# Paired heads: two banks for the weighed values, four in the ring for scores, projections and output rows

## The diff under test

The number of banks in the ring becomes four, the transposes move to the two banks behind them, and the weighed values get the last two. Even units use one of these, odd units the other, and the first weighing of a unit waits for the fold of the unit two before it. The lists of steps stay as they are.

```diff
--- before.py
+++ after.py
@@ -1424,7 +1424,7 @@
     ("final", 5), ("final", 6), ("final", 7),
 ]
 RATES = [s for s in FINAL if s[0] == "rate"]
-RING = 5
+RING = 4
 EARLY = [("q_up", 0, 0), ("k_up", 0), ("q_up", 0, 1), ("k_up", 1)]
 USERS = ("k_up", "q_up", "v_up", "score", "out", "own")
 TURNERS = ("turn", "v_turn")
@@ -1490,7 +1490,7 @@
         junk = prob[:, 0, 2:4, :].rearrange("p t c -> p (t c)")
 
         bank = keep["bank"][4:8] + keep["bank"][0:4]
-        ring_ps, turn_ps, o_ps = bank[0:RING], bank[5:7], bank[7]
+        ring_ps, turn_ps, o_ps = bank[0:RING], bank[4:6], bank[6:8]
 
         table_loaded = sem("table_loaded")
         q_loaded, kv_loaded, o_loaded = sem("q_loaded"), sem("kv_loaded"), sem("o_loaded")
@@ -1711,7 +1711,7 @@
                         rows = slice(hd * B_V, (hd + 1) * B_V)
 
                         act.wait_ge(o_done, N + 1)
-                        act.activation(o_low[0:B_V, :], o_ps[B_V:2 * B_V, :], ACT.Copy).then_inc(o_copied, 1)
+                        act.activation(o_low[0:B_V, :], o_ps[s[1] % 2][B_V:2 * B_V, :], ACT.Copy).then_inc(o_copied, 1)
                     elif s[0] == "y":
                         N = unit(p, s[1])
                         hd, b = UNITS[s[1] % 4]
@@ -1798,7 +1798,7 @@
                         rows = slice(hd * B_V, (hd + 1) * B_V)
                         dve.wait_ge(o_copied, N + 1)
 
-                        dve.tensor_tensor(y[rows, b, :], o_ps[0:B_V, :], o_low[0:B_V, :], ALU.add).then_inc(o_taken, 1)
+                        dve.tensor_tensor(y[rows, b, :], o_ps[s[1] % 2][0:B_V, :], o_low[0:B_V, :], ALU.add).then_inc(o_taken, 1)
                         if by_vector(p, s[1]):
                             dve.wait_ge(o_taken, N + 1)
                             if s[1] == 2:
@@ -1922,11 +1922,11 @@
                         hd, b = UNITS[u % 4]
 
                         pe.wait_ge(turn_taken, turning(p, ("turn", u, kb))[0] + 1)
-                        if kb == 0 and not (first and u == 0):
-                            pe.wait_ge(o_taken, N)
+                        if kb == 0 and not (first and u < 2):
+                            pe.wait_ge(o_taken, N - 1)
                         for part in (HI, LO):
 
-                            ins = pe.matmul(o_ps[:, :], v[:, b, kb, hd, :], pT[part][:, kb % 2, :],
+                            ins = pe.matmul(o_ps[u % 2][:, :], v[:, b, kb, hd, :], pT[part][:, kb % 2, :],
                                             start=(kb == 0 and part == HI), stop=(kb == 3 and part == LO))
                         if kb == 3:
                             ins.then_inc(o_done, 1)
```

## The program it belongs to

```python
def blockwise_attention(q, k, v):          # q, k: 96 wide, v: 64 wide
    ...
    def one_block(qblk):
        s = jnp.einsum('bqhd,bkhd->bhqk', qblk, k).astype(jnp.float32) * scale
        p = jax.nn.softmax(s, axis=-1).astype(v.dtype)
        return jnp.einsum('bhqk,bkhd->bqhd', p, v)

def mla_mixer(h, w_in, q_norm_g, w_q_up, kv_norm_g, w_kv_up, w_out):
    ...
    q = (rms_norm(c_q, q_norm_g) @ w_q_up).reshape(B, S, B_HEADS, B_NOPE + B_ROPE)
    kv = (rms_norm(c_kv, kv_norm_g) @ w_kv_up).reshape(B, S, B_HEADS, B_NOPE + B_V)
    ...
    o = blockwise_attention(qf, kf, kv[..., B_NOPE:])
    y = o.reshape(B, S, B_BRANCH) * jax.nn.silu(gate)
    return y @ w_out
```

## The kernel as it stood

| | |
|---|---|
| median of 3 runs | 1795.48 us |
| the profiled execution | 1794.99 us, span 1793.2 us |
| busy over the span: TensorE, weight loads | 1726.0 us (96%), 1454.9 us |
| busy over the span: VectorE, ScalarE, GpSimd | 1103.4, 723.8, 410.7 us |
| 1500 to 1560 us: TensorE, weight loads | 60.00, 49.67 of 60 us, granted clock 1.00 |
| 1500 to 1560 us: VectorE, ScalarE, GpSimd | 52.52, 46.25, 44.45 us |
| 1740 to 1793 us: TensorE, VectorE, ScalarE | 35.46, 46.12, 29.56 of 53 us |

### Profiler output for the unedited kernel

One profiled execution on the slowest core, in us unless ns is written; L12 is line 12 of the kernel. 1 busy time (PEld: TensorE's weight loads), 2 busy tenths in 40 slices (PEclk: granted clock), 3 DMA queues, 4 the chain that ended last, 5 costly groups with the idle time before them and its releaser, 6 DMA issues. The chain is left out here.

```text
span 1793.2 us, 24677 instructions
## 1 busy us (share of the span) xinstructions
PE 1726.0 (96%) x8720; PEld 1454.9 (81%) x8720; DVE 1103.4 (62%) x1973; ACT 723.8 (40%) x1465; POOL 410.7 (23%) x325
## 2 busy tenths in 40 slices
PE   6999999999999999999999999979998999999996
PEld 5888888888888888888888888769786788888884
DVE  5444555455445446356355454663897898989988
ACT  5232322322312312322232232252315877777775
POOL 1002002002002001000200200121004877777772
PEclk9999999999999999999999999999999999999998
DMA  4111011112012111111111101020100000000002
GB/s 164 43 64 48 29 39 63 36 36 71 23 35 70 35 35 58 35 35 58 47 35 58 48 24 36 1 83 31 59 0 27 27 27 26 26 26 20 6 13 112
DMA packets 23241, 76.75 MB, mean 43 GB/s; under 512 B 3088, under 2 KB 3216, under 8 KB 22928
## 3 DMA queue, kind: packets, MB, share of 16 engines
q1 hardware_dynamic: 23184, 75.98, 12.5%
HBM read 71.77 MB, written 4.19 MB: 42 GB/s over the span
## 5 line engine op out<-in xcount | busy, mean ns | idle before, releaser
L766 PE MATMUL bankA<-hTh,wh 128*128 128x512 f32 x1280 | 505.8, 395 | 0.4 <-DVE hTl L505 0.4
L766 PE MATMUL bankA<-hTh,wl 128*128 128x512 f32 x1280 | 498.8, 390 | 0.0
L766 PE MATMUL bankA<-hTl,wh 128*128 128x512 f32 x1280 | 498.6, 390 | 0.0
L304 POOL TENSOR_TENSOR prob<-prob,wt_blk 128x1024 f32<-128x1024 f32 x16 | 42.9, 2684 | 1047.5 <-DVE wt_blk L650 1047.5
L766 PEld LDWEIGHTS bankA<-hTh,wl 128*128 128x128 f32 x1280 | 240.2, 188 | 51.0
L766 PEld LDWEIGHTS bankA<-hTh,wh 128*128 128x128 f32 x1280 | 240.6, 188 | 50.4 <-issue 3.5
L766 PEld LDWEIGHTS bankA<-hTl,wh 128*128 128x128 f32 x1280 | 240.7, 188 | 46.5
L555 DVE TENSOR_TENSOR qk<-bankA,qk 128x512 fp32r<-128x512 f32 x96 | 66.4, 691 | 337.4 <-ACT qk L370 337.4
L370 ACT ACTIVATE qk<-bankA 128x512 fp32r<-128x512 f32 x96 | 57.2, 596 | 421.3 <-PE bankA L766 356.5
L531 DVE TENSOR_TENSOR wl<-raw,wh 128x1024 fp32r<-128x1024 f32 x78 | 98.8, 1267 | 32.4 <-ACT wh L340 29.9
L1607 POOL TENSOR_TENSOR probb<-probb,inv 128x512 f32<-128x512 f32 x96 | 100.0, 1042 | 46.5 <-DVE inv L1789 40.5
(11 more groups left out here) (228 smaller groups left out, 3457.6 us busy)
## 6 DMA issues: line engine op xcount, KB each, us to landing
raw<-a_w_in SPq DMA_DIRECT2D x80, 512.0 KB, 3.3
bias<-alibi SPq DMA_DIRECT2D x8, 512.0 KB, 4.5
raw_out<-a_w_out SPq DMA_DIRECT2D x8, 512.0 KB, 5.3
gateT<-b_w_gate SPq DMA_DIRECT2D x8, 512.0 KB, 4.1
raw_o<-b_w_out SPq DMA_DIRECT2D x16, 256.0 KB, 2.6
raw_q<-b_w_q SPq DMA_DIRECT2D x8, 384.0 KB, 3.9
X<-x_prompt SPq DMA_DIRECT2D x4, 512.0 KB, 5.3
X<-x_sample SPq DMA_DIRECT2D x4, 512.0 KB, 8.6
```

What stands on the lines that cost most here:

```text
L766: ins = pe.matmul(proj_ps[b][:, :], w[a][:, slot, k * P:(k + 1) * P], hT[c][:, k, b * S:(b + 1) * S], start=(i == 0), stop=(i == last))
```

## Forecast, written ahead of the run

TensorE was taken to bound the paired-head stage; six full pairs at 1.5 us give 9 us, first and last pair about 1 us, less about 1 us absorbed: +9 us, so 1804.5 us, between 1798.5 and 1811.

## Timing with the edit

Slower: a run takes 0.6% more time than it did.

The changed kernel takes 1806.3 us (median of 4 runs, 1805.61 to 1807.1) against 1795.68 us before (4 runs, 1794.8 to 1795.95): a ratio of 1.006, interval 1.0045 to 1.0075, or 10.6 us more. The profiled execution's span went from 1793.2 to 1803.8 us.

What follows compares the result with a forecast made beforehand.

Steps and rivals of the forecast that it cites:

- TensorE bounds the stage, so its stalls are paid in full: Paired-head stage: TensorE, busy 60.00 of 60.00 us from 1500 us, is the limit; whatever makes it wait adds time.
- The second bank for the weighed values: Weighing (L1929): it removes a wait that hardly exists, 3.0 us in all from 1385 us to the end; nothing gained.
- The matmuls that wait, and for what: Full pairs: ring users need the bank four places back, still held by a score block whose exponential ends late.
- the three places that were named: Pair from 1503.74 us: second value projection, score block (2, 0) and ninth output row, stalled 0.6, 0.25 and 0.35 us.
- 1.5 us of stall a pair, 9 us in six: Six full pairs: three stalls plus some 0.3 us at just-in-time places make 1.5 us a pair, 9 us together.
- Places judged just in time: Other ring places in a full pair, where banks come free just in time: some 0.3 us a pair.
- About 1 us in the first and last pair together: First and last pair of the paired-head stage: a loss of about 1 us together, beside the six full pairs.
- Some 1 us absorbed: Whole sum: about 1 us of the added delay is absorbed and taken off the total.
- The total of 9 us: Whole kernel: net change of +9 us, to 1804.5 us; slower by over 0.2% given chance 0.85.
- The other side: Ring banks free in time for all but one place, 0.1 us a pair, returned by second weighed bank: 1795 us.

## Looking back

### Why the prediction was right in its direction, its mechanism and its total, and wrong in how it shared the loss out

The kernel became 10.6 us slower (1806.3 against 1795.68 us), and the main cause is the ring's fifth bank, the ring being the PSUM banks that projections, score blocks and output rows use in turn. With the ring cut to four and nothing else changed, the kernel took 1806.78 us beside 1795.19 us of the kernel before, with the same waits and the same six full pairs (313.69 us, against 313.67 us in the changed kernel and 307.32 us before).

- *TensorE bounds the stage, so its stalls are paid in full.* Right for the six full pairs. TensorE was busy for all of a middle stretch before (60.00 of 60 us), and delays of 0.47, 0.22 and 0.29 us at three matmuls of a pair, 0.98 us together, are nearly the whole 1.06 us by which a pair grew. With the first of the three taken away, by an exponential that ScalarE takes earlier, six pairs took 310.99 us, 2.7 us less, and nothing was lost again later in a pair. The page "Perfetto Trace Analysis" of the Trainium skill ("Optimization Strategy") reads a gap that repeats on the engine that should be saturated as a possible sign of too few buffers; the trace agrees here, as the second value projection's weight load waited in each of the six pairs, 2.8 us in all.
- *The second bank for the weighed values (the product of probabilities and values) returns nothing.* Right. TensorE's weight loads at this product waited 5.1 us before and 5.1 us after, and with one such bank or two beside a ring of four the kernel took 1806.78 or 1806.3 us.
- *The matmuls that wait, and for what.* Right at the three places that were named, the second value projection, a score block and an output row: a bank of the ring was still held by a score block, whose exponential stood on ScalarE behind a copy that TensorE releases late. When ScalarE took the exponential that the value projection waits for ahead of the copy, that wait was gone. The two other places were not tried one by one.
- *1.5 us of stall a pair, 9 us in six.* Too much: 1.06 us a pair, 6.35 us in six. Two terms of the sum were too large by about 0.2 us each. The stalls were put at 0.6, 0.25 and 0.35 us, with 0.25 us of each for the read of the exponential's sum and a weight load that can't go ahead (by its own rows the third would have been 0.28 us: a bank freed 0.03 us after the matmul's old start, and the 0.25 us). After a wait of the ring the matmul starts 0.14 to 0.22 us after the exponential's end, and the stalls were 0.47, 0.22 and 0.29 us. Places judged just in time lost 0.1 us a pair, not 0.3.
- *About 1 us in the first and last pair together.* This step failed: the last pair and the end lost 4.0 us. The last pair has a list of steps of its own, and in it an exponential stands behind a rope (the rotation of a query projection) that goes through VectorE and GpSimd; one query projection waited 2.09 us for its bank. With that exponential moved ahead, 2.28 us came back and the kernel took 1803.35 us. Two output rows of the last pair lose another 0.6 and 1.1 us, by the starts of the same matmuls before and after. About 0.5 us more at the output rows near the end is made good within 2 us, where the wait for the last high and low parts, 1.0 us before, falls to 0.4 us.
- *Some 1 us absorbed.* Not in the full pairs. In the first pair about that much was, and partly by luck. A value projection started 2.8 us later than before, set against the matmul ahead of it, which was made good as the score block behind it had waited 2.72 us for another engine before. Two later score blocks waited 0.17 and 0.19 us for an exponential's bank and lost 0.9 us by their starts. But TensorE's slow stretches fell otherwise: the granted clock from 1366.8 to 1370.3 us was 0.89, against 0.51 before, and that gave the 0.9 us back. In the profile with the ring alone cut the clock there was 0.50, and the first pair lost 1.5 us.

The total of 9 us was near 10.6 us partly by luck, because a term that was too large and one that was too small met. The other side, banks that come free in time at all but one place, was not what happened: three places waited in every full pair.

Five banks in the ring and two for the weighed values together were not tried. The page "PSUM — Partial Sum Buffer" of the Trainium skill ("Specifications (TRN2)") gives eight banks a partition; the kernel names eight, and with the two for transposes this would make nine.

### What to carry to other kernels

Before a buffer is moved from one pool to another, read for each pool what now waits for it: a pool whose waits hardly show gains nothing by a second buffer, and a pool without waits may have just enough. For a ring of n that is to become n - 1, set each user's start against the release of the user n - 1 places back, through the whole list, and through every variant of the list: the last pair's own list and the end behind it cost 4.0 us, against 1.06 us for a full pair. Where a buffer must go, look whether the engine that frees it has the release behind work it must wait for; one step moved ahead on ScalarE brought back 2.7 us of the 6.35 us that six pairs had lost.

### What the runs showed of the hardware that was not expected

The same wait of TensorE had two prices. In the changed kernel it sat idle for 2.09 us and went on at a granted clock of 1.00; in the run with an earlier exponential in the first seven pairs it sat idle for 2.11 us at the same place, and from the third one on the matmuls then started 0.40 to 0.43 us apart instead of 0.23, about half the rate, which is the lower of the two levels (1.2 instead of 2.4 GHz), for some 3.5 us. By the starts of the same matmuls it cost 1.5 us of that execution. What makes one such wait end in the slower clock and the other not is left open.
